# Two-layer encoder: router fed by transposes of raw x in halves, norm weights inside the router's weights

### What is the reference?

```python
def rms_norm(x, g):
    y = x * lax.rsqrt(jnp.mean(x * x, axis=-1, keepdims=True) + RMS_EPS)
    return y * g

for layer in range(DEPTH):
    x = x + mixer(rms_norm(x, norm_mix_g[layer]))   # ends in an output projection
    h = rms_norm(x, norm_ffn_g[layer])              # the norm in question
    x = x + hier_moe(h, ...)
return rms_norm(x, norm_final_g)

def hier_moe(h, ...):
    g_logit = h @ w_group + b_group                  # 4 groups
    e_logit = einsum('td,gde->tge', h, w_er) + b_er  # 4 x 8 experts
    # softmax over groups, top group, top 2 experts in it;
    # each expert: (silu(xb @ w_gate[e]) * (xb @ w_up[e])) @ w_down[e], weighted by its gate
```

### Which lines change?

In both layers the transposes read x itself, half a tile at a time, as soon as a half is added. The gains are multiplied into the router's weights (dve_join_router), and the inverse root of the mean square into the logits, tile by tile (dve_logits), together with the biases. The rows of h are made beside that: a half times the gain on VectorE, then a scaling by the inverse root on ScalarE, then the store. Squares are summed by halves. The transposes of the last tile go to another place (HT3). In the program of the loads, the third home's "down" now waits only for the logits of three tiles, and stands ahead of "up", which waits for the stores of h.

```diff
@@ the parts of the norm, per half h of tile t in layer l @@
+        def pe_half(pe, l, t, h):
+            pe.wait_ge(o_ev.s, half_added(l, t, h))
...
+            for c in range(4):
+                i = nc.tensor.transpose(half_bank(l, t, h)[:, c * P:(c + 1) * P],
+                                        xv[:, t, HALF * h + c:HALF * (h + 1):4], ident)
+            i.then_inc(n_hp.s, 1)
...
+        def act_half_square(act, A_, l, t, h):
...
+            A_(nc.scalar.activation(DUMP[i % 2], xv[:, t, HALF * h:HALF * (h + 1)], ACT.Square,
+                                    accum_out=QS[:, 2 * t + h:2 * t + h + 1]), n_sq)
...
+        def act_rows(act, A_, l, t):
+            act.wait_ge(q_ri.s, NT * l + t + 1)
+            act.wait_ge(q_g.s, 2 * NT * l + half_order(l, t, 1))
+            A_(nc.scalar.activation(hN[:, t, :], hN[:, t, :], ACT.Copy, scale=QRI[:, t:t + 1]), q_h)
+            act.wait_ge(q_h.s, NT * l + t + 1)
+            act.dma_start(h_dram[t * P:(t + 1) * P, :], hN[:, t, :]).then_inc(h_st, 16)
+        def dve_half_gain(dve, V, l, t, h):
...
+            V(nc.vector.tensor_tensor(o, x4, g4, ALU.mult), q_g)
...
+        def dve_half_out(dve, V, l, t):
+            dve.wait_ge(n_hp.s, 8 * (2 * l + 1) + half_order(l, t, 1))
+            V(nc.vector.tensor_copy(half_home(t, 1), half_bank(l, t, 1)[:, :].rearrange("p (c n) -> p c n", c=4)), n_ed)
...
+        def dve_logits(dve, V, l, t):
+            dve.wait_ge(g_lg.s, NT * l + max(t + 1, NT - 1))
+            V(nc.vector.scalar_tensor_tensor(rt("lg")[:, 36 * t:36 * t + 36], logits_home(t), QRI[:, t:t + 1],
+                                             rt("bias"), ALU.mult, ALU.add))
@@ the loads @@
             b2 = NE * l + 2
             sp.dma_start(W2[0], wg_v[b2]).then_inc(w2_in[0], 16)
+            sp.wait_ge(g_lg.s, NT * (l + 1) - 1)
+            sp.dma_start(W2[2], wd_v[b2]).then_inc(w2_in[2], 16)
             sp.wait_ge(h_st, 16 * NT * (l + 1) + 16)
-            sp.wait_ge(n_hp.s, 16 * (l + 1))
             sp.dma_start(W2[1], wu_v[b2]).then_inc(w2_in[1], 16)
-            sp.wait_ge(g_lg.s, l + 1)
-            sp.wait_ge(xg_ld[0], 16 * (NE // 2) * l + 16)
-            sp.dma_start(W2[2], wd_v[b2]).then_inc(w2_in[2], 16)
@@ TensorE, layer 0: middle() and late() stand inside each product, after its 4th and before its last block @@
+                def middle():
+                    if i:
+                        pe_half(pe, 0, (i - 1) % NT, (i - 1) // NT)
+                def late():
+                    if i > NT:
+                        pe_logits(pe, 0, t - 1, 0)
+                        pe_logits(pe, 0, t - 1, 1)
+                    if i == 2 * NT - 1:
+                        pe_logits(pe, 0, t, 0)
+                product(t, n, bank[4 + i % 3], middle, late)
+            pe_half(pe, 0, NT - 1, 1)
+            pe_logits(pe, 0, NT - 1, 1)
+            pe_keep_busy(6, *([512] * 6))
@@ VectorE, layer 0, behind the last add @@
+            dve_half_out(dve, V, 0, NT - 1)
+            for t in range(NT - 1):
+                dve_logits(dve, V, 0, t)
+            dve_inverse_root(dve, V, 0, NT - 1)
+            dve_half_gain(dve, V, 0, NT - 1, 1)
+            dve_logits(dve, V, 0, NT - 1)
@@ TensorE, layer 1: last_tile(n, part) is the output projection of tile 3 @@
             last_tile(0, 0)
+            pe.wait_ge(s_b.s, 16)
+            for t in range(2):
+                for h in range(2):
+                    pe_half(pe, 1, t, h)
             last_tile(0, 1)
-            pe_norm_tile(pe, 3, 0)
-            pe_norm_tile(pe, 3, 1)
+            for h in range(2):
+                pe_half(pe, 1, 2, h)
+            for t in range(2):
+                for h in range(2):
+                    pe_logits(pe, 1, t, h)
             last_tile(1, 0)
-            pe.wait_ge(o_ev.s, 2 * NT + 12)
-            pe_logits(pe, 1, 0)
-            pe_logits(pe, 1, 1)
-            last_tile(1, 1)
-            pe_norm_tile(pe, 3, 2)
-            pe_keep_busy(6, 512)
-            pe_logits(pe, 1, 2)
-            pe_norm_tile(pe, 3, 3)
-            pe_keep_busy(6, 256)
-            pe_logits(pe, 1, 3)
-            pe_keep_busy(6, *([512] * 7))
+            pe_half(pe, 1, 3, 0)
+            for h in range(2):
+                pe_logits(pe, 1, 2, h)
+            last_tile(1, 1, lambda: pe_logits(pe, 1, 3, 0))
+            pe_half(pe, 1, 3, 1)
+            pe_logits(pe, 1, 3, 1)
+            pe_keep_busy(6, *([512] * 6))
```

More of the change, by code:

```diff
@@ L197, in encoder @@
         passed = sem("wait_passed")
-        x_in = [sem(f"x_tile{t}_loaded") for t in range(NT)]
+        x_in = [sem(f"x_or_y_rows_of_tile{t}_loaded") for t in range(NT)]
         class Count:
@@ L227, in encoder @@
         x_new = Count("x_updated")
+        q_ri, q_g, q_h = Count("x_inverse_root"), Count("x_half_gained"), Count("router_rows")
         p_tr, p_ev, c_tr, c_ev = (Count(n) for n in ("s5_rows_transposed", "s5_rows_out", "s5_c_transposed", "s5_c_out"))
@@ L250, in act_norm @@
                 for t in range(NT):
-                    act_norm_tile(act, A_, n, t, ready)
+                    act_norm_square(act, A_, n, t, ready)
+                    act_norm_root(act, A_, n, t)
                 return
@@ L259, in act_norm @@
                 act_norm_root(act, A_, n, t)
[L261 to L268, removed]
         def act_norm_square(act, A_, n, t, ready):
@@ L274, in act_norm_square @@
             ready(act, t)
-            if n:
-                act.wait_ge(n_h.s, NT * (n - 1) + t + 1)
             A_(nc.scalar.activation(hN[:, t, :], xv[:, t, :], ACT.Square, accum_out=ss[0][:, t:t + 1]), n_sq)
@@ L282, in act_norm_root @@
             A_(nc.scalar.activation(ss[2][:, t:t + 1], ss[1][:, t:t + 1], ACT.Sqrt), n_rt)
-        NS_T = sb("norm_small", 17)
+        NS_T = sb("norm_small", 37)
+        QS, QB, QRT, QRI = NS_T[:, 17:25], NS_T[:, 25:29], NS_T[:, 29:33], NS_T[:, 33:37]
         WARM = NS_T[:, 16:17]
@@ L296, in dve_norm_mean @@
             ss = [v[:, t:t + 1] for v in small_norm(n)]
-            dve.wait_ge(n_sq.s, NT * n + t + 1)
+            dve.wait_ge(n_sq.s, NT * (n + n // 2) + t + 1)
             V(nc.vector.tensor_scalar(ss[1], ss[0], 1.0 / D, 1e-6, ALU.mult, ALU.add), n_ms)
@@ L306, in dve_norm_rows @@
                 dve.wait_ge(gn_in if n else id_in, 16 * n if n else 32)
[L307 to L315, removed]
+            V(nc.vector.scalar_tensor_tensor(hN[:, t, :], xv[:, t, :], ss[3], GN[:, :], ALU.mult, ALU.mult), n_h)
         def dve_norm_evacs(dve, V, n):
@@ L323, in dve_norm_evac @@
             V(nc.vector.tensor_copy(hT[:, 4:8, t * P:(t + 1) * P],
-                                    bank[norm_bank(n, t) + 1][:, :].rearrange("p (c n) -> p c n", c=4)), n_ed)
+                                    bank[2 * t + 1][:, :].rearrange("p (c n) -> p c n", c=4)), n_ed)
         def act_norm_evac(act, A_, n):
@@ L332, in act_norm_evac_tile @@
             A_(nc.scalar.copy(hT[:, 0:4, t * P:(t + 1) * P],
-                              bank[norm_bank(n, t)][:, :].rearrange("p (c n) -> p c n", c=4)), n_ea)
+                              bank[2 * t][:, :].rearrange("p (c n) -> p c n", c=4)), n_ea)
         def pe_norm(pe, n):
@@ L339, in pe_norm_tile @@
         def pe_norm_tile(pe, n, t):
[L340 to L343, removed]
+            pe.wait_ge(n_h.s, NT * (n // 2) + t + 1)
             for hf in range(2):
                 for c4 in range(4):
-                    cols = hN[:, t, HALF * hf + c4:HALF * (hf + 1):4] if n % 2 else hN[:, t, 4 * hf + c4::KC]
-                    i = nc.tensor.transpose(bank[norm_bank(n, t) + hf][:, c4 * P:(c4 + 1) * P], cols, ident)
+                    i = nc.tensor.transpose(bank[2 * t + hf][:, c4 * P:(c4 + 1) * P], hN[:, t, 4 * hf + c4::KC], ident)
                 i.then_inc(n_hp.s, 1)
@@ L352, in hT_ready, with half_bank, half_home, half_order @@
             eng.wait_ge(n_ed.s, NT * (n + 1))
+        DUMP = [cut(WK, 9216 + HALF * b, HALF) for b in range(2)]
+        HT3 = cut(WK, 10240, KC * P).rearrange("p (c n) -> p c n", c=KC)
+        def half_bank(l, t, h):
+            return bank[(2 * t + h) % 4 if l else t]
+        def half_home(t, h):
+            return (HT3 if t == NT - 1 else hT[:, :, t * P:(t + 1) * P])[:, 4 * h:4 * h + 4, :]
+        def half_order(l, t, h):
+            return 2 * t + h + 1 if l else NT * h + t + 1
+        def half_added(l, t, h):
+            if l == 0:
+                return NT * h + t + 1
+            return 2 * NT + (4 * t + 2 * (h + 1) if t < NT - 1 else 4 * (NT - 1) + h + 1)
@@ new lines, in pe_half @@
+        def pe_half(pe, l, t, h):
+            pe.wait_ge(o_ev.s, half_added(l, t, h))
+            if l == 0 and h:
+                pe.wait_ge(n_ea.s, NT + t + 1)
+            if l and t >= 2:
+                pe.wait_ge((n_ed if h else n_ea).s, NT * 3 + t - 1)
+            for c in range(4):
+                i = nc.tensor.transpose(half_bank(l, t, h)[:, c * P:(c + 1) * P],
```

(192 more changed lines are left out.)

5 lines of the change are left out of this document (removed).

### What does the profiler show before the change?

The page is one execution under the profiler, slowest core; times in us unless marked ns, Lnnn a source line. Parts: engine busy times, 40 slices in busy tenths (PEclk is TensorE's granted clock), DMA queues, the critical chain, the costliest instruction groups (busy, mean ns, idle before and its releaser), DMA issues. The chain is left out here.

```text
span 1554.7 us, 18834 instructions
## 1 busy us (share of the span) xinstructions
PE 1385.9 (89%) x7005; PEld 660.8 (43%) x7005; DVE 531.4 (34%) x1254; ACT 244.9 (16%) x522; POOL 196.3 (13%) x362
## 2 busy tenths in 40 slices
PE   6999998999997887888899989999999788878786
PEld 3544584454333332333334547865333233323332
DVE  6999986251111111011132166635111111111115
ACT  3211221121000000000021145421000000000002
POOL 5300000011211111111100000001211111111100
PEclk9999999999999999999999999999999999999999
DMA  8314535379999999999995110188999999999995
GB/s 249 127 55 91 66 123 227 125 268 412 425 425 425 429 426 426 426 426 427 428 380 212 54 55 1 70 323 310 416 426 426 425 429 424 428 426 427 425 429 240
DMA packets 75308, 479.35 MB, mean 308 GB/s; under 512 B 16408, under 2 KB 23320, under 8 KB 49648
## 3 DMA queue, kind: packets, MB, share of 16 engines
q1 hardware_dynamic: 62672, 454.36, 72.4%
q0 software_dynamic: 11152, 19.27, 3.5%
q10 hardware_dynamic: 1424, 4.89, 0.8%
HBM read 468.01 MB, written 26.74 MB: 318 GB/s over the span
## 5 line engine op out<-in xcount | busy, mean ns | idle before, releaser
L706 PE MATMUL psum<-ring,work 128*64 128x512 f32 x704 | 333.9, 630 | 52.2 <-DMA ring<-in_moe_w_up 52.1
L707 PE MATMUL psum<-ring,work 128*64 128x512 f32 x704 | 334.3, 631 | 0.0
L900 DVE TENSOR_TENSOR work<-work,psum 64x512 f32<-64x512 f32 x64 | 44.1, 690 | 542.7 <-ACT work L858 542.6
L706 PEld LDWEIGHTS psum<-ring,work 128*64 128x64 f32 x704 | 98.8, 144 | 265.0 <-issue 223.5
L721 PE MATMUL psum<-ring,work 128*64 128x512 f32 x704 | 160.7, 597 | 31.3 <-DVE work L903 31.0
L706 PE MATMUL psum<-work 128*64 128x512 f32 x320 | 150.8, 627 | 23.2 <-DMA work<-in_moe_w_up 23.2
L858 ACT ACTIVATE work<-psum 64x512 f32<-64x512 f32 x64 | 37.8, 591 | 792.8 <-PE psum L707 792.8
L707 PE MATMUL psum<-work 128*64 128x512 f32 x320 | 151.2, 628 | 0.0
L906 DVE COPY work<-psum 128x512 f32<-128x512 f32 x60 | 41.5, 692 | 231.2 <-PE psum L721 231.2
L1813 PE MATMUL psum<-ring,hT 128*128 128x512 f32 x256 | 113.7, 601 | 0.0
L707 PEld LDWEIGHTS psum<-ring,work 128*64 128x64 f32 x704 | 98.8, 144 | 1.9
(11 more groups left out here) (386 smaller groups left out, 1607.3 us busy)
## 6 DMA issues: line engine op xcount, KB each, us to landing
ring<-in_moe_w_down SPq DMA_DIRECT2D x44, 2048.0 KB, 36.5
ring<-in_moe_w_gate SPq DMA_DIRECT2D x40, 2048.0 KB, 32.1
ring<-in_moe_w_up SPq DMA_DIRECT2D x40, 2048.0 KB, 36.6
work<-in_moe_w_gate SPq DMA_DIRECT2D x20, 2048.0 KB, 32.0
work<-in_moe_w_up SPq DMA_DIRECT2D x20, 2048.0 KB, 36.5
hT<-in_moe_w_down SPq DMA_DIRECT2D x20, 2048.0 KB, 36.9
ring<-in_hyb_w_in SPq DMA_DIRECT2D x5, 2048.0 KB, 9.3
ring<-in_moe_w_gate SPq DMA_DIRECT2D x8, 1024.0 KB, 8.1
```

The source lines that it names most:

```text
L706: nc.tensor.matmul(bank[2 + b][0:BLK, :], x, g[:, c, :], start=c == 0, stop=c == KC - 1)
L707: i = nc.tensor.matmul(bank[2 + b][BLK:P, :], x, u[:, c, :], start=c == 0, stop=c == KC - 1)
L900: nc.vector.tensor_tensor(HD[b], AA[b], bank[2 + b][BLK:P, :], ALU.mult).then_inc(done, 1)
```

### How fast was the old version?

| | before |
|---|---|
| median of three runs | 1555.98 us (1553.92 to 1558.78) |
| profiled execution's span | 1554.7 us |
| TensorE busy | 1385.9 us (89%) |
| VectorE busy | 531.4 us (34%) |
| ScalarE busy | 244.9 us (16%) |
| GpSimd busy | 196.3 us (13%) |
| HBM traffic over the span | 318 GB/s |
| DMA share, 345 to 400 us (experts of layer 0) | 1.00, 412 GB/s |
| DMA share, 270 to 345 us (end of mixer 0, router) | 0.50, 190 GB/s |
| granted TensorE clock, 1044 to 1057 us (router of layer 1) | 0.59 to 0.62 |

### What was predicted before the run?

The path from output projection through router to the first gather of h was taken to bound the kernel, with expert weights streaming behind at DMA share near 1. 1556.0 + 6.5 (layer 0) - 1 (layer 1) = 1561.5 us, range 1549.5 to 1571.

### Did it help?

New time over old: 1.008, so slower.

The changed kernel takes 1567.7 us (median of four runs, 1565.74 to 1570.5), the kernel before, measured beside it, 1555.06 us. The ratio is 1.008, with a 95% interval of 1.0066 to 1.0093: slower by 0.8%. The profiled execution was the fastest of the four, with a span of 1563.9 us, 9.2 us above that of before.

The account below looks back on a forecast made before the run.

Parts of the forecast that it names:

- The last half of x comes about 6 us later, and the router's list still 0.6 us earlier in layer 0: Layer 0, before the gather: about 6 us of transposes and logits move ahead of the last product; router gains perhaps 0.6 us.
- The last store leaves near 328 and h lands near 340.5: Layer 0, storing h: last store at about 328 instead of 320.7 us, h landing near 340.5.
- a third 2 MB load ahead of the store: Load queue: two 2 MB loads stood ahead of h's last store; the change adds another, so h lands near 340.5 us.
- The gather starts 2 us late and takes 4.5 us longer: Layer 0, first gather: waits for h, starts near 341.5 us, runs beside a load; loss 2 + 4.5, about 6.5 us.
- the crowding: First gather beside the other waiting load: 7.1 to 9.3 us beside traffic, 2.9 alone; 4.5 us in layer 0.
- Layer 1 gains 1 us: Layer 1, up to the first gather: router gains about 5 us, late h and crowded gather return about 4.
- The router's gain: Layer 1, router and what precedes it: filled TensorE gaps and no stretch at clock 0.6 save about 5 us.
- The 4 us that were put against the gain: Layer 1: h landing near 1060 us and the crowded gather give about 4 us back.
- The way to the other side: Both layers: stores pass between loads, h precedes the lists, gathers stay near 3 us; 1550.5 us. Faster overall: chance 0.27.

### Why the prediction had the right direction and half the size

The kernel is slower by 0.8% because the rows of h are stored later than before, and because the load that waits for that store then runs beside the first gather of each layer. The gather takes 8.1 us (layer 0) and 7.8 us (layer 1) where 2.9 and 2.7 were needed, the first block starts later, and with it the stream of weights behind it: in layer 0 the first load into a home that the first block frees leaves at 356.8 us instead of 347.5. With that load held back until the gather had landed, the changed kernel took 1559.07 us instead of 1567.7; with the same load put beside the gather in the kernel before, and nothing else changed, it took 1571.13 instead of 1555.24. An early store of h without holding that load back was not run.

The prediction said 1561.5 us in a range of 1549.5 to 1571, and slower as the likeliest: 5.5 us of loss, where the medians show 12.6. Step by step:

- **The last half of x comes about 6 us later, and the router's list still 0.6 us earlier in layer 0.** The addition came 7.2 us later, the list 0.1 us earlier (337.66 against 337.74). Both hold an offset of 1.4 us that stood already at the first addition of the output projection (266.08 against 264.72), a point that scatters by 4 us between the traces; counted from there the last half comes 5.8 us later and the list 1.4 us earlier. The moved work was paid nearly in full ahead of the last product.
- **The last store leaves near 328 and h lands near 340.5.** 328.6 and 340.75. The numbers held. The reason given for the landing, a third 2 MB load ahead of the store, stood for 0.7 us of the sum (12.5 us in place of 11.8) and is worth at most 1: with two loads ahead the store took 11.1 us, with three 12.1, in layer 1 11.6 and 11.8. The late issue, 7.9 us after that of before (6.6 counted from the first addition), is what makes h late. The Trainium skill's page "DMA: Bandwidth & Descriptors" says in "Queues, rings and completion order" that each DMA engine takes turns between the queue rows that have work, a packet at a time; by that a store on ScalarE's queue need not wait for all that SyncE has queued. The trace agrees: the store landed at 340.75 us, the third load, issued 4.1 us ahead of it, only at 344.9. What a turn moves differs: in the kernel before, from 320 to 332.6 us, SyncE's queue moved 3.31 MB in 234 packets (14 KB each), ScalarE's 0.52 MB in 144 (3.6 KB), and GpSimd's, with a 512 KB load of gains issued 0.3 us after the store, as much as ScalarE's. By turns the store gets a sixth of the 346 GB/s of that stretch, some 9 of its 11.8 us (an estimate from these counts). No run took the load of gains away.
- **The gather starts 2 us late and takes 4.5 us longer.** 2.8 us (1.4 counted from the first addition) and 5.1: the mechanism was right, the crowding a little larger than forecast.
- **What was not in the sum:** behind the gather. TensorE idled 7.78 us for it, the granted clock fell to 0.50, and the four transposes took 1.13 us instead of 0.69; from them to the first block it was 2.8 us instead of 1.5. That is 1.3 us in each layer. Layer 0 lost 9.2 us in the traces, 7.8 counted from the first addition, not 6.5.
- **Layer 1 gains 1 us.** This is the step that failed by sign: counted from the last addition of tile 2, its first block came 0.9 us later. The router's gain was even larger than forecast (its list 7.3 us earlier instead of 5, and where the granted clock was 0.61 it is now 1.00). But the late h took 2.2 us of that from the gather's start, the stretch from there to the transposes was 4.7 us longer (7.81 against 3.15), and the start behind them again 1.3 us: 8.2 us in all. The 4 us that were put against the gain were half of it.
- **From the trace to the median.** The two profiled executions differ by 9.2 us, the medians by 12.6; the profiled one was the fastest of its four. Of the 9.2 us, 7.8 lie in layer 0, 0.9 in layer 1 and 1.4 ahead of the first addition; 0.9 are regained in the stages of the experts and the second mixer. The 3.4 us between the two differences are not shown by a trace; the start of the output projection alone scatters by 4 us between traces.

The way to the other side that the prediction named, stores landing before the list and gathers near 3 us, with 1550.5 us, is what a run showed in which both were brought about: the last tile's rows were made and stored ahead of its last addition (with an older value of x), the waiting load came after the gather, and the kernel took 1552.7 us, 0.32% below the kernel before. Its stored rows of that tile are not the right ones, so this times the way and is no kernel to use. It shows that the shorter way to the router is worth something, and that the late h and the crowded gather spend it.

### What carries over to other kernels?

A shorter path to a decision is worth only what its slowest companion allows: if the data that the decision selects are made behind it, they set the start. Look at what each semaphore releases: a large load that waits for the same store as a small, urgent transfer leaves together with it. Let the load wait for the urgent transfer instead; here that one wait was worth 8.6 us.

### What did the runs show of the hardware?

- A 512 KB store on ScalarE's queue took 11.1 to 12.4 us beside weight loads and a 512 KB load on GpSimd's queue, whether two or three loads of 2 MB were issued ahead of it; the three stores ahead of it in layer 0 of the kernel before, with no load beside them, took 2.6, 2.6 and 3.0 us.
- The first gather of a layer took 2.7 to 3.3 us where the loads ahead of it had landed or ran for at most 3.2 us more, 7.5 to 8.1 us when a 2 MB load was issued 0.8 to 1.4 us ahead of it, and 4.0 to 5.0 us beside the last 3.7 to 4.6 us of the third of three loads. In all the crowded cases it landed between 1.3 us before and 0.4 us after the end of that load, so it cost about what was left of the load; the traces do not show why.
- In the changed kernel TensorE idled 7.8 us (layer 0) and 6.7 us (layer 1) for the gather, and the four transposes behind it took 1.13 us, in layer 0 at a granted clock of 0.50, the lower level; in the run that stored h early and held the load back, the clock was 1.00 from 341 to 359 us.
